# Attention outputs made transposed, with the scale and the combination of the two sides folded into the probabilities' product, in an eight-core decoder layer

## What was changed

The normalisation of a head's softmax, the sign and weight of its side and the sum over the two sides are put into a 128x64 matrix (`fold`); the transposes of the probabilities are replaced by products with it, so that they leave as 128 keys x 64 tokens. The outputs' product has its operands swapped, so that it leaves with the value columns on partitions. The head norm's sum of squares is a product with a column of 1/128 (two matmuls of one column), and its root is applied behind the output projection, head by head, as heads are added to x one after the other; the step that stacks both sides, the head norm on tokens and the last turn are gone. Two buffers each hold the turned probabilities and the fold. The value steps of tile 4 go from the prologue to the slots, behind those of tile 7; its tokens are loaded (0.5 MB) and split a second time for them. The four other row places open for gather 14 and no more for gather 12. The order of the prologue is now a written list: in it two steps of tiles 6 and 7, ("key", 6, 0) and ("key", 7, 0), stand ahead of the first ("match", 0, 0), where before it was one, and keys of tiles 4 and 5 stand between the steps of the attention. Searches are put in groups of steps, and the attention of piece 1 has slots of its own, 13 to 32 (before, it was spread evenly over 12 to 36). One weight load and the load of w_q go ahead of ten small ones.

```diff
+AGAIN, AGAIN_AS = 4, TT
+LATE_VALUES = LATE + [AGAIN]
...
-OPEN = 12
+OPEN = 14
...
+def query_groups(s, p):
+    steps = query_steps(s, p)
+    cut = [steps.index(("query", s, p, QUERY_STEPS // 2)), steps.index(("turn_query", s, p)), steps.index(("match", s, p)), steps.index(("choose", s, p, 0)) + 1]
+    cut += range(cut[-1] + 1, len(steps) + 1)
+    return [steps[a:b] for a, b in zip([0] + cut, cut)]
...
     def begin(h):
-        return [("scores", s, h), ("max", s, h)] if h < HEADS else []
-
-    steps = begin(0) + [("exp", s, 0)]
-    for h in range(HEADS):
-        steps += begin(h + 1) + [("turn_probs", s, h), ("copy_probs", s, h)] + [("exp", s, h + 1)] * (h + 1 < HEADS)
-        steps += [("outputs", s, h), ("scale", s, h)]
-    steps += [("combine", s), ("combine_squares", s), ("combine_sums", s)] + [("w_out", s, i) for i in range(4)]
-    steps += [("combine_norm", s), ("turn_a", s), ("copy_a", s)] + [("split_x", AHEAD[2]), ("split_x", AHEAD[3])] * (s == 0) + [("w_out", s, i) for i in range(4, KT)]
-    return steps + [("add_x", s), ("turn_h2", s), ("copy_h2", s)]
-
-
-
-ROOM = {"scores": 1, "turn_probs": 1, "turn_a": 1, "add_x": 3, "turn_h2": 2, "copy_query": 2}
+        return [("scores", s, h), ("max", s, h)]
+
+    def soften(h):
+        return [("exp", s, h), ("fold", s, h)]
+
+    def turn(h):
+        return [("turn_probs", s, h), ("copy_probs", s, h)]
+
+    def output(h):
+        return [("outputs", s, h), ("head_out", s, h)]
+
+    def project(h):
+        return [("head_mean", s, h), ("w_out", s, h), ("add_head", s, h)]
+
+    conv = [("w_out_conv", s, i) for i in range(2 * CT)]
+    if s:
+        groups = {13: begin(0), 14: soften(0) + begin(1), 15: turn(0) + soften(1), 18: output(0), 19: project(0) + turn(1), 20: begin(2),
+                  21: output(1) + soften(2), 22: begin(3), 23: project(1) + turn(2) + soften(3), 24: output(2), 25: project(2) + turn(3),
+                  26: conv[:2], 27: conv[2:] + [("add_conv", s)], 28: output(3), 29: project(3) + [("add_x", s)], 32: [("turn_h2", s), ("copy_h2", s)]}
+        return groups
+    steps = begin(0) + soften(0) + begin(1) + turn(0) + soften(1) + begin(2) + output(0) + turn(1) + soften(2) + begin(3) + output(1)
+    steps += project(0) + turn(2) + soften(3) + project(1) + output(2) + conv[:2] + turn(3) + project(2) + conv[2:] + output(3) + [("add_conv", s)]
+    steps += project(3)
+    return steps + [("add_x", s)] + [("split_x", AHEAD[3])] * (s == 0) + [ ("turn_h2", s), ("copy_h2", s)]
...
-    ahead = keys_of(AHEAD[0]) + values_of(AHEAD[0]) + keys_of(AHEAD[1])
+    steps += keys_of(3) + [("turn_k", 2), ("key_sums", 3), ("ln_var",), ("key_norm", 3)]
+    steps += values_of(3)[:6] + [("turn_k", 3), ("split_x", 5)] + values_of(3)[6:] + [("value_out", 3), ("token_rms", 3)]
+
+    ahead = keys_of(AHEAD[0]) + keys_of(AHEAD[1])
...
+    def spread_groups(groups, first, last):
+        for i, steps in enumerate(groups):
+            at[first + (i if i < 4 else 4 + (i - 4) * (last - first - 4) // (len(groups) - 4))] += steps
+
+    late = [x for n in LATE_VALUES for x in values_of(n)[:4] + [("split_x", AGAIN_AS)] * (n == LATE[2]) + values_of(n)[4:] + [("value_out", n)]]
     at[0] += late[:5] + [("key_norm", LATE[1])]
     at[1] += [("key_sums", LATE[2]), ("turn_k", LATE[1])]
     at[2] += [("key_norm", LATE[2])]
     at[3] += [("turn_k", LATE[2])]
-    spread(late[5:], 1, 8)
-    spread(query_steps(0, 1), 7, 12)
+    spread(late[5:], 1, 10)
+    spread_groups(query_groups(0, 1), 7, 14)
     for s in range(PIECES):
         for p in range(1, PAIRS):
             if (s, p) == (0, 1):
                 continue
             due = s * SLOTS + p * TOPK - AHEAD_OF - 1
-            spread(query_steps(s, p), due - TOPK + 2, due)
-
-    spread(attention_steps(1), 12, 36)
-    spread(query_steps(1, 0), SLOTS - AHEAD_OF - 9, SLOTS - AHEAD_OF - 1)
+            spread_groups(query_groups(s, p), due - (9 if (s, p) == (0, 2) else 10 if (s, p) == (0, 3) else TOPK - 2), due)
+
+    for slot, steps in attention_steps(1).items():
+        at[slot] += steps
+    spread_groups(query_groups(1, 0), SLOTS - AHEAD_OF - 11, SLOTS - AHEAD_OF - 1)
...
-    probT = over.sb("probT", [P, TT, P])
+    probT = over.sb("probT", [P, 2, TT, T])
...
+            sp.wait_ge(*full("value", LATE[0]))
+            tokens(AGAIN_AS)
+
+            for n in (LATE[1], AGAIN):
                 sp.wait_ge(*full("value", n))
             query_weights(0, 2)
...
+            def head_mean(s, h):
+                pool.wait_ge(head_asked, s * HEADS + h + 1)
+                inverse_root(head_r[:, h:h + 1]).then_inc(head_root, 1)
...
+                source = AGAIN_AS if (kind, n) == ("value", AGAIN) else n
                 if n == 0 and k in (0, FIRST):
                     pe.wait_ge(x_part_lo_ready, 1 if k == 0 else 2)
                 elif k == 0:
-                    pe.wait_ge(x_lo_ready, n)
+                    pe.wait_ge(x_lo_ready, source)
                 if k == 0:
                     begin(kind, n)
                 if n == 0:
                     pe.wait_ge(w_lo_ready, c * KT + k + 1)
-                upper, lower = x_hi_of(n), x_of(n)[1]
+                upper, lower = x_hi_of(source), x_of(source)[1]
...
             def turn_probs(s, h):
-                pe.wait_ge(*empty("scores", s, h))
+
+                pe.wait_ge(fold_ready, s * HEADS + h + 1)
                 begin("turn_probs", s, h)
                 for b in range(CONTEXT[s] // P):
-                    last = pe.transpose(place("turn_probs", s, h)[:, b * P:(b + 1) * P], prob[:, b * P:(b + 1) * P], ident[:])
+                    last = pe.matmul(place("turn_probs", s, h)[:, b * T:(b + 1) * T], prob[:, b * P:(b + 1) * P], fold[h % 2][:], start=True, stop=True)
                 last.then_inc(fills("turn_probs", s, h), 1)
 
             def outputs(s, h):
+
                 pe.wait_ge(*empty("turn_probs", s, h))
                 begin("outputs", s, h)
                 blocks = CONTEXT[s] // P
                 for b in range(blocks):
-                    last = pe.matmul(place("outputs", s, h)[:, 0:DV], probT[:, b], values[:, b, h * DV:(h + 1) * DV],
+                    last = pe.matmul(place("outputs", s, h)[:, 0:T], values[:, b, h * DV:(h + 1) * DV], probT[:, h % 2, b],
                                      start=(b == 0), stop=(b == blocks - 1))
                 last.then_inc(fills("outputs", s, h), 1)
 
-            def combine(s):
-
-                pe.wait_ge(*empty("outputs", s, HEADS - 1))
-                pe.wait_ge(*empty("outputs", s, HEADS - 2))
-                begin("combine", s)
-                pe.matmul(place("combine", s)[:], ident_dup[:], o_norm[:].rearrange("p h d -> p (h d)"), start=True, stop=True)\
-                  .then_inc(fills("combine", s), 1)
-
-            def project_out(s, i):
-                job = ("w_out", s)
-                k = W_OUT_STEPS[i]
+            def head_mean(s, h):
+
+                pe.wait_ge(made, MADE)
+                pe.wait_ge(head_squared, s * HEADS + h + 1)
+                pe.wait_ge(head_copied, s * HEADS + h + 1)
+                for n in range(HALVES):
+                    last = pe.matmul(place("outputs", s, h)[n * T:(n + 1) * T, T:T + 1], o_sq[h % 2][:], mean_col[:], start=True, stop=True)
+                last.then_inc(head_mean_ready, 1)
+
+            def project_out(job, x, k, first=True, final=True):
+                if first:
+                    begin(*job)
+                for n in range(HALVES):
+                    last = pe.matmul(place(*job)[n * T:(n + 1) * T, 0:HALF], x, w_out[:, k, n * HALF:(n + 1) * HALF], start=first, stop=final)
+                if final:
+                    last.then_inc(fills(*job), 1)
+
+            def project_head(s, h):
+                pe.wait_ge(w_out_loaded, 16)
+                project_out(("w_out", s, h), mixed_a[:, h], h)
+
+            def project_conv(s, i):
                 if i == 0:
                     pe.wait_ge(w_out_loaded, 16)
                     pe.wait_ge(conv_out_ready, 2)
-                    begin(*job)
-                if k == 0:
-                    pe.wait_ge(*empty("turn_a", s))
-                x = mixed_a[:, k] if k < HEADS else conv_out[:, k - HEADS, s]
-                for n in range(HALVES):
-                    last = pe.matmul(place(*job)[n * T:(n + 1) * T, 0:HALF], x, w_out[:, k, n * HALF:(n + 1) * HALF], start=(i == 0), stop=(i == KT - 1))
-                if i == KT - 1:
-                    last.then_inc(fills(*job), 1)
+                project_out(("w_out_conv", s), conv_out[:, i, s], HEADS + i, i == 0, i == 2 * CT - 1)
...
             def copy_probs(s, h):
                 blocks = CONTEXT[s] // P
                 act.wait_ge(*full("turn_probs", s, h))
-                if h:
-                    act.wait_ge(*full("outputs", s, h - 1))
-                act.activation(probT[:, 0:blocks].rearrange("p b t -> p (b t)"), place("turn_probs", s, h)[:, 0:blocks * P], ACT.Copy)\
```

(129 more changed lines are left out.)

24 lines of the change are left out of this document (10 added, 14 removed).

## The computation

```python
h = rmsnorm(x, norm1_g)
q, k, v, cf_a, cf_gate, sc_b, sc_c, sc_x = split(h @ w_in)   # q, k, v 512 wide: 4 heads
q, k = rmsnorm per 64 columns                                  # two sides c of 64 a head
p = softmax(causal(q[h, c] @ k[h, c].T / 8))
a = (p[:, 0] - lam * p[:, 1]) @ v                              # [tokens, 4, 128]
a = rmsnorm(a, subln_g) * (1 - lam_init)                       # per head of 128
x = x + concat(a, conv module, short conv) @ w_out
q = rmsnorm(x, norm2_g) @ peer_wq                              # PEER: 8 heads, two halves
eid, g = top 16 of 128 x 128 sums of two lists, softmax of them
x = x + sum over 8 x 16 experts of g * gelu(u_tab[eid] . h2) * v_tab[eid]
```

## Baseline

| what | value |
| --- | --- |
| median of three runs | 588.68 us (587.33 to 606.73) |
| the profiled execution's own time | 584.97 us |
| its span on the slowest core, and on all | 582.8 us (577.9 to 582.8) |
| TensorE busy | 431.8 us, 74% of the span |
| VectorE, ScalarE, GpSimd busy | 313.2, 230.6, 170.7 us |
| moved by DMA | 172.75 MB, of it 134.23 MB of expert rows |
| first gather issued, last one issued | at 145.7 us, at 556.0 us |

### Its profile

How to read it: one execution, slowest core, us unless ns; L and a number is a source line. 1 busy time by engine, 2 the same in 40 slices (tenths; PEclk the granted TensorE clock), 3 DMA queues, 4 the chain that set the end, 5 groups by cost and what they waited for, 6 DMA issues and landing times.

```text
span 582.8 us, 5630 instructions; the slowest of 8 cores (577.9 to 582.8 us)
## 1 busy us (share of the span) xinstructions
PE 431.8 (74%) x1750; PEld 202.2 (35%) x1750; DVE 313.2 (54%) x777; ACT 230.6 (40%) x581; POOL 170.7 (29%) x168
## 2 busy tenths in 40 slices
PE   5999998899997677859765855656655866566565
PEld 4797976647653223434210311211210211001000
DVE  3846973244642675744864376385467348443343
ACT  4841366321341275663352235224324222422222
POOL 3010122011541353224434253433323333332300
PEclk8999998999999888788967685765865665655555
DMA  7989754623799999999999999999999999999993
GB/s 225 327 293 315 245 174 151 191 57 144 238 305 329 334 313 335 337 341 336 327 342 338 345 335 344 330 338 328 343 343 336 330 346 335 346 336 338 329 342 113
DMA packets 26445, 172.75 MB, mean 296 GB/s; under 512 B 4016, under 2 KB 4272, under 8 KB 8368
## 3 DMA queue, kind: packets, MB, share of 16 engines
q0 software_dynamic: 18432, 134.23, 67.9%
q1 hardware_dynamic: 7840, 38.04, 19.8%
q10 hardware_dynamic: 144, 0.13, 0.2%
HBM read 171.86 MB, written 0.52 MB: 296 GB/s over the span
## 4 chain that ended last, share of the span: by engine, by line
DMA 41%; PE 32%; DVE 14%; ACT 6%; issue 4%; POOL 1%; SPq 0%; POOLq 0%; DVEq 0%; ACTq 0%
DMA rows<-in_table,expert 37%; PE out_ps L896 8%; PE out_ps L771 7%; DVE rows L1405 5%; PE wide_ps L771 3%; DMA wq_late<-in_wq 3%; PE turn_ps L739 2%; PE turn_ps L863 2%; PE turn_ps L808 2%; PE wide_ps L831 2%; DMA w_kv<-in_w_kv 2%; DVE conv L1183 1%; PE wide_ps L747 1%; PE wide_ps L791 1%; ACT act_out L1092 1%
## 5 line engine op out<-in xcount | busy, mean ns | idle before, releaser
L896 PE MATMUL out_ps<-rows,diag 128*64 128x512 f32 x512 | 200.0, 879 | 122.6 <-ACT diag L1095 122.4
L1405 DVE CUSTOM_DVE_ANT_0 rows<-rows,h 128x1024 f32<-128x1024 f32 x128 | 156.1, 1225 | 137.2 <-DMA rows<-in_table,expert 135.6
L680 POOL DMA_INDIRECT rows<-in_table,expert x128 | 140.1, 1095 | 264.0 <-PE out_ps L896 239.4
L896 PEld LDWEIGHTS out_ps<-rows,diag 128*64 128x64 f32 x512 | 34.3, 175 | 251.0 <-ACT diag L1095 241.6
L1090 ACT ACTIVATE act_out<-act_in 128x1 f32<-128x1 f32 x128 | 26.1, 204 | 240.2 <-DVE act_in L1405 238.3
L1095 ACT ACTIVATE diag<-ident_dup,act_out 128x64 f32<-128x64 f32 x128 | 44.8, 350 | 4.2
L1092 ACT ACTIVATE act_out<-act_out,gate 128x1 f32<-128x1 f32 x128 | 38.0, 297 | 4.3
L685 POOL TENSOR_TENSOR group_r<-group_r,minus_half 128x8 f32<-128x8 f32 x11 | 21.0, 1905 | 63.7 <-DVE group_r L1223 63.7
L771 PE MATMUL out_ps<-w_hi,x_hi 128*128 128x512 f32 x48 | 20.3, 422 | 5.7 <-DVE w_kv_lo L1288 5.7
L739 PE MATMUL turn_ps<-own,w_conv 128*128 128x188 f32 (+2 forms) x160 | 21.5, 295 | 0.2 <-ACT conv_z L941 0.2
L739 PEld LDWEIGHTS turn_ps<-own,w_conv 128*128 128x128 f32 x160 | 21.2, 190 | 1.0 <-issue 0.9
(11 more groups left out here) (198 smaller groups left out, 588.0 us busy)
## 6 DMA issues: line engine op xcount, KB each, us to landing
wq_pair<-in_wq SPq DMA_DIRECT2D x3, 2048.0 KB, 10.2
w_conv<-in_w_conv SPq DMA_DIRECT2D x5, 1024.0 KB, 12.8
x_tok<-in_x_tok SPq DMA_DIRECT2D x8, 512.0 KB, 13.6
w_out<-in_w_out SPq DMA_DIRECT2D x1, 4096.0 KB, 16.1
wq_late<-in_wq SPq DMA_DIRECT2D x2, 2048.0 KB, 14.1
w_kv<-in_w_kv SPq DMA_DIRECT2D x7, 512.0 KB, 13.6
x_t<-in_x_t SPq DMA_DIRECT2D x4, 512.0 KB, 11.8
w_q<-in_w_q SPq DMA_DIRECT2D x1, 2048.0 KB, 16.1
```

The lines of the kernel that those rows point to most:

```text
L680: pool.indirect_dma_start(rows[b][:], None, table, bass.IndirectOffsetOnAxis(ap=expert[:, g:g + 1], axis=0)).then_inc(gathered[b], 16)
L896: last = pe.matmul(sum_place(g // SLOTS, half), diag[g % DIAGS][:], rows[ROW_PLACE[g]][:, D + half * HALF:D + (half + 1) * HALF], start=Fa ...
L1405: dve.tensor_tensor_reduce(out=row[:, 0:D], in0=row[:, 0:D], in1=h2[g // SLOTS][:], scale=1.0, scalar=0.0, op0=ALU.mult, op1=ALU.add, accu ...
```

## Timing with the edit

The edit cost 0.73% of the run time.

The kernel after takes 591.61 us (median of 4, 591.13 to 592.58) against 588.0 us before (median of 4; 587.3 of the three that count): a ratio of 1.0073, with a 95% interval of 1.0057 to 1.0089. It is slower by 0.7%, a small step but a clear one, and to the side that was not forecast. (One run of before, 606.73 us, and two cores in the profiled run of "before, attention bunched" ran at a lower clock and are left out, here and in what follows.)

The account below looks back on a forecast made before the run. It took TensorE to bound the kernel before the first gather and the DMA queues from there on. 588.7 - 6 + 2.4 gave about 585, with a smoother second attention 584 us, between 577 and 590.

Parts of the forecast that it names:

- 2.4 us given back in the gather phase: Gather phase: second load of x tile 4, 1.5 us; eight more value steps, 0.4 us and perhaps another 0.5 us.
- a smoother second attention: Gather phase: may give one or two us more, taking the forecast from about 585 to 584 us.
- The start of the gathers: Prologue, bound by TensorE: first gather and first dot come some 6 us sooner (4.9 - 2.2 + 3).
- seven steps less: Before the first gather: tile 4's eight value steps leave, one more key step comes ahead; at 0.70 us each, 4.9 us.
- 2.2 us more for the turn: Attention before the first gather: turning probabilities by a true product, two instructions a block, costs some 2.2 us more.
- 3 us won from idle time: TensorE's two gappy stretches before the first gather: new order and two probability buffers win back about 3 of 3.8 us.
- the eight small means: Attention before the first gather: eight tiny means add some 1.5 us by estimate; dropped sum and last turn offset them.
- The late values: Gather phase: eight more value steps, 5.6 us, hold the phase with four row places longer, at 315 instead of 337 GB/s.
- The strongest way to the other side: Gather slots: four value steps and a sum take 3.8 us against 3.1 us; nine slots lose 6 us, giving 591 us.

Follow-up runs that it names:

- before, attention bunched: The kernel before with one line changed: the attention steps of piece 1, in their old form, in slots 13 to 29, not 12 to 35; 1.0037 of before.

## Afterwards

### Why the prediction was wrong

The forecast was 584 us, from 588.7: the first gather 6 us sooner, 2.4 us given back in the gather phase, and another one or two won there by a smoother second attention. Measured were 591.6 us. The gathers started 2.1 us sooner in the mean of the cores and took 7.5 us longer.

**The second attention: the step that turned the sign.** The prediction took its new slots for a smoothing. They are a bunching: the attention of piece 1 stands in slots 13 to 29 (its last turn in 32) where it was spread over 12 to 36, and each turn of the probabilities costs more TensorE time. That is the main cause of the slowdown. With nothing but this attention spread evenly again over slots 12 to 36 the kernel took 585.0 us, beside 585.8 us for the kernel before in the same session, a ratio of 0.9989 (0.9979 to 1.0000), where the change as made gave 1.0073; the gathers took 411.0 us from first to last issue and not 416.1. The chain of waits of the kernel after shows how the time is lost (core 6; L941 adds the rows of a slot, L1474 is a slot's dot product, L1058 the exponential, L1317 the fold, L866 the output projection):

```profile
258.73 1.28 ACT L1058
260.03 1.21 ACT prob L1058 x2
261.27 0.17 DVE coef L1314
261.47 0.32 DVE fold L1317
261.78 1.13 DVE rows L1474
262.96 0.21 ACT act_out L1130
263.19 0.30 ACT act_out L1132
263.52 0.36 ACT diag L1135
...
263.92 1.97 PE out_ps L941 x4
...
266.00 1.81 PE turn_ps L866 x4
267.81 3.61 PE wide_ps L840 x16
271.42 1.91 PE out_ps L941 x4
273.33 3.28 PE turn_ps L866 x8
276.61 0.86 PE out_ps L941 x4
```

The fold makes VectorE wait for the exponential ahead of the slot's dot product, so TensorE stands idle for 2.9 us up to 263.9. Its granted clock from 264 to 276 us is then 0.50, the lower of its two levels (1.2 GHz), and just there dense steps stand: the turn takes 3.61 us, against 1.94 us for the same sixteen instructions 12 us before. The rows of a slot are added every 5.2 to 7.5 us, where a megabyte at 337 GB/s takes 3.1, so row places come free late and the DMA share falls to 0.65 by 275 to 280 us. The same 2.9 us gap stands on all eight cores. On seven the clock stayed at 0.50 for 13 to 14 us behind it; on the eighth it was back at full after under 4 us, its DMA share from 265 to 280 us was 0.96, and its gathers took 408.5 us, no longer than before. The Trainium skill ("TensorE: Matmul & The Clock Gate", "What's actually happening") has a clock of 1.2 or 2.4 GHz that is set by how busy the array has been recently. The trace agrees in the fall to 0.50 about the end of the idle 2.9 us, on every core; on core 6 it then stayed there although TensorE was busy for all of the 12 us from 264 to 276 us.

That density counts, and not VectorE's longest wait there, was shown two ways. In the evenly spread kernel VectorE waits 7.5 to 7.8 us at the same place, as long as in the change as made (7.4 to 7.6 us on seven cores), and the DMA share from 265 to 280 us stays at 0.97 or more. And the old attention, untouched but pressed into slots 13 to 29 of the kernel before, made that kernel slower by 0.4% (0.15 to 0.6%), its gathers 4.1 us longer. (The addition behind that wait, moved a slot later, gave 590.2 us, 1.0088 of before; but the wait only fell to 4.5 to 6.6 us, so that run decides nothing.)

The fall of the clock is not the cause by itself. The old attention pressed together had its holes, DMA shares of 0.69 to 0.76 on three cores from 240 to 250 us, at a granted clock of 0.92 to 1.00. On core 6 the clock was the same as in the kernel before, 0.66 from 230 to 240 us and 1.00 from 240 to 250 us, and the share in the second window was 0.74 against 1.02. How much the clock adds in the change as made is read from the cores of one kernel and not shown by an experiment; nor was it measured how the rest divides between the dearer turn, the waits for the fold and the chosen slots.

**The start of the gathers: right in its terms, short of one.** The prediction's sum was 4.9 us for seven steps less, 2.2 us more for the turn, and 3 us won from idle time. The traces of the slowest cores give, up to the first gather, 118.2 and 112.9 us of key and value steps (5.3 less), 16.1 and 17.7 us of turn, outputs, projection and sums (1.6 more), and 4.6 and 2.0 us of idle time from 90 to 145 us (2.6 won). (No row stood behind the 1.5 us put for the eight small means; they took 1.1 us.) What it left out is the new order of loads and steps at 30 to 60 us. There TensorE now idles 3.0 us and not 0.2, behind ScalarE, which waits for ten small loads that were put behind 3 MB of weights:

```profile
ACT kT L1042 <- DMA lam<-in_lam_vectors: 8.1, 1, 8.1
```

Behind the wait its clock is 0.66 from 50 to 60 us, and the convolution products take 24.7 us in place of 21.5. Together these eat the gain: -5.3 + 1.6 - 2.6 + 2.8 + 3.2 is -0.3 us, and -0.8 us was measured between these two cores. In the mean of the eight cores TensorE idles 3.6 us from 30 to 90 us, where before it was 0.7. The Trainium skill ("DMA: Bandwidth & Descriptors", "Queues, rings and completion order") says that descriptors are consumed in ring order on each DMA engine; the trace agrees: behind the 3 MB the last small load landed 17.8 us after its issue, at 51.1 us, and with the small loads ahead again 14.1 us after it, at 40.1 us (core 6). But the load order was not the whole of it. With the small loads ahead again, the first gather stayed at 142.2 us in the mean and the idle time at 3.6 us, since TensorE then waited (up to 5.7 us) for the tokens of tile 2; on the one core without that wait it came at 138.0 us. With the steps of tile 2 put later too, TensorE waited 2.9 us on every core for a split that now stood behind the query product, and it came at 141.7 us. Which order would give the 6 us stays open.

**The late values: right in kind.** Their cost in the slots was put at 2.4 us. With the attention even, the gathers take 2.4 us longer than before (411.0 and 408.6), though other parts of the change are in that too; the loss shows as a hole at 185 to 195 us (shares 0.69 and 0.62), where row places wait for the last value step and TensorE is busy 9.4 of the 10 us (core 7). With the values of tile 4 put back into the prologue the share from 185 to 205 us was 0.94 or more on all eight cores. The strongest way to the other side was given as just this, at 591 us. The number came true, and not for that reason: the even spread took the slowdown away with the late values still in the slots. What the late values are worth was not measured: with them back in the prologue the kernel took 603.6 us, the first gather 13.2 us later and the gathers at 415.0 us, but in that run VectorE also stood 8.5 to 9.0 us in the split of tile 6, whose tokens then came later.

### What to carry to other kernels

Where transfers are fed by steps that share the engines in order, count a stretch's work per slot at the lower of the clock levels that its trace shows, and compare it with the time of one transfer: the same steps cost 5 us more over 17 slots here than over 24. Before an earlier start is booked, list the loads that the new order asks for sooner and look up when each lands; a wait that is taken away uncovers the next one. Read all cores: on the one whose clock came back soonest the gathers took 408.5 us, on the others 412.4 to 420.0 us, and the slowest core's trace alone does not show that.

### What was not expected of the hardware

- A gap of 2.9 us on TensorE was followed by 13 to 14 us at a granted clock of 0.50 on seven cores, although on core 6 TensorE was busy for all of the 12 us from 264 to 276 us. On the eighth core the same gap, with the same steps behind it, was followed by under 4 us at 0.50. One kernel's cores then spread over 576.4 to 589.7 us, where before they lay within 577.9 to 582.8.
- Turning four blocks of probabilities with a product of 64 columns (0.84 to 1.03 us a head) was dearer than four transposes of 128 columns (0.60 us). Half the columns saved only 0.1 to 0.3 us against a product of 128 columns, the outputs' in the kernel before (eight instructions in 1.16 us).
